# Values of two strided attention groups made in natural token order and reordered through HBM; mixture shares kept by token residue on 16 rows and spread over four banks

## The diff under test

The values of groups 1 and 2 are made together, in natural token order and 512 columns wide, before group 0 begins; they are stored to a scratch tensor in HBM, and each of the two groups loads its 256 columns with tokens of equal residue together. `stm` gets 128 rows of 128 columns, of which rows 32r to 32r+3 hold the tokens of residue r; `shares` is recorded at once instead of deferred. `weigh` is done in two halves of three tiles, ahead of the third and the fourth product of branch a (before: all six ahead of the first product of branch b), each half with twelve matmuls of 4 rows by 128 columns over four banks and four multiplications of 128x384. A normalization factor after the first feed-forward part is made for 4 token tiles instead of 8.

```diff
-        xt, ht = self.postnorm(lambda c: self.gh[:, 0, c:c + 1], ft, xt, 2, product, store, n=8)
+        xt, ht = self.postnorm(lambda c: self.gh[:, 0, c:c + 1], ft, xt, 2, product, store)
...
-        stm = tile([4, 6, T], RA + 62 * K)
+        stm = tile([128, 6, 128], RA + 62 * K)
         tb_t = self.load(tb[:], D["dil"], fr)
+        stm_z = (self.step("ones", dst=stm[:], t=fr), "d")
+        vn = tile([128, 4, 512], RA + 66 * K)
+        v_n = self.tokens_first("vb12", 512, 2, H, lambda t: vn[:, t, :], fr, by=(self.nv, self.nv_tok))
+        vst = self.load(D["values"].rearrange("(t p) c -> p t c", p=128), vn[:], v_n)
...
-            v_t = self.tokens_first(f"vb{g}", 256, 4, H, lambda t: vg[:, t, :], frg,
-                                    toks_of=lambda a, t, g=g: perm_tile(a, g, t),
-                                    by=(self.nv[:, 4 * (g > 0):4 * (g > 0) + 4], self.nv_tok))
+            if g == 0:
+                v_t = self.tokens_first("vb0", 256, 4, H, lambda t: vg[:, t, :], frg, by=(self.nv, self.nv_tok))
+            else:
+                v_t = self.load(vg[:], D["values"].rearrange("(l r) c -> l r c", r=4)[:, :, 256 * (g - 1):256 * g], frg, vst)
...
-                                  st=[perm_tile(stm[:, 2 * g + k_, :], g, t) for k_ in range(2)])
+                                  st=residues(stm, bk, g, t), st_t=stm_z)
...
-        fr0 = self.now()
-        wmin = tile([128, T], RA + 76 * K)[0:4, :]
+        wmin = tile([128, 128], RA + 65 * K)
         al = []
-
-        def shares():
-            n = self.step("shares", stm=stm, w=wmin, t=[stm_t, fr0])
-
-            def sums():
-                k = self.step("shares2", stm=stm, w=wmin, t=[(n, "a", g) for g in range(3)])
-                al.append((k, "d"))
-            self.turns.append(sums)
-        self.turns.append(shares)
+        n = self.step("shares", stm=stm, w=wmin, t=[stm_t, fr])
+
+        def sums(n=n):
+            k = self.step("shares2", stm=stm, w=wmin, t=[(n, "a", g) for g in range(3)])
+            al.append((k, "d"))
+        self.turns.append(sums)
...
-        def weigh():
-            two = Ring([tile([128, T], RA + (74 + 2 * n) * K) for n in range(2)])
-            two.free = [[fr], [fr, al]]
-            for c6 in range(6):
-                b, bank, bt = OB.take()
-                i, s, f = two.take()
-                n = self.step("weigh", c6=c6, stm=stm[:, 2 * (c6 // 2) + 1, :], al=al, bank=bank, bt=bt, s=s, f=f,
-                              o=obf[:, c6, :], ot=obf_t)
-                OB.give(b, (n, "d"))
-                wv = self.split(ob[:, 0, c6, :], ob[:, 1, c6, :], s[:], (n, "d"), fr)
-                two.give(i, *wv)
-                ob_t.append(wv)
+        weighed = [tile([128, 3, T], RA + (66 + 6 * i) * K) for i in range(2)]
+
+        def weigh(c0):
+
+            s = weighed[c0 // 3]
+            got = [OB.take() for r in range(4)]
+            n = self.step("weigh", cs=range(c0, c0 + 3), stm=stm, al=al, banks=[g[1] for g in got], bts=[g[2] for g in got],
+                          s=s, f=fr, o=obf[:, c0:c0 + 3, :], ot=obf_t)
+            for r in range(4):
+                OB.give(got[r][0], (n, "d", r))
+            for k in range(3):
+                ob_t.append(self.split(ob[:, 0, c0 + k, :], ob[:, 1, c0 + k, :], s[:, k, :], (n, "d", 3), fr))
...
-            ("gb", 0, [("brb", 0, list(range(6)))], lambda c: (ob[:, 0, c, :], ob[:, 1, c, :], ob_t[c]))], 4, before=weigh)
+            ("gb", 0, [("brb", 0, list(range(6)))], lambda c: (ob[:, 0, c, :], ob[:, 1, c, :], ob_t[c]))], 4,
+            hooks={(0, 0, 2): lambda: weigh(0), (0, 0, 3): lambda: weigh(3)})
...
+def residues(stm, bank, g, t):
+
+    src = bank[0:4, 0:256].rearrange("p (k c) -> p k c", k=2)
+    if g > 0:
+        return [(stm[32 * t:32 * t + 4, 2 * g:2 * g + 2, :], src)]
+    return [(stm[32 * r:32 * r + 4, 0:2, 32 * t:32 * t + 32], src[:, :, r:r + 125:4]) for r in range(4)]
...
         elif kind == "weigh":
-            e.wait_ge(s["bt"], s["al"], P.c_tok)
-            c = s["c6"] % 2
-            e.then_inc(pe.matmul(s["bank"][:], P.cn("sel")[0:4, c * 128:(c + 1) * 128], s["stm"], start=True, stop=True),
-                       "stats", (n, "pe"))
+            e.wait_ge(*s["bts"], s["al"], P.c_tok)
+            for k, c6 in enumerate(s["cs"]):
+                c = c6 % 2
+                for r in range(4):
+                    ins = pe.matmul(s["banks"][r][:, k * 128:(k + 1) * 128],
+                                    P.cn("sel")[32 * r:32 * r + 4, c * 128:(c + 1) * 128],
+                                    s["stm"][32 * r:32 * r + 4, 2 * (c6 // 2) + 1, :], start=True, stop=True)
+                    if k == 2:
+                        e.then_inc(ins, "stats", (n, "pe", r))
...
         elif kind == "weigh":
-            e.wait_ge((n, "pe"), s["f"], s["ot"])
-            vec(dve.tensor_tensor(s["s"][:], s["bank"][:], s["o"], ALU.mult), (n, "d"))
+            for r in range(4):
+                s4, o4 = (a.rearrange("p c (l r) -> p c l r", r=4)[:, :, :, r] for a in (s["s"][:], s["o"]))
+                e.wait_ge((n, "pe", r), s["f"], s["ot"])
+                vec(dve.tensor_tensor(s4, s["banks"][r][:, 0:384].rearrange("p (c l) -> p c l", c=3), o4, ALU.mult), (n, "d", r))
```

More of the change, by code:

```diff
@@ L923, in rope_tables, with merge @@
             self.rope_done.append(self.rope_tok[-1])
-    def merge(self, mg, fr, branches, group, before=None):
+    def merge(self, mg, fr, branches, group, hooks=None):
         toks = [None] * KC
@@ L943, in merge @@
             fetch(j + 3)
-            if before is not None and (m0, n, m) == (0, 1, 0):
-                before()
-                fr = self.now()
+            if hooks:
+                hooks.get((m0, n, m), lambda: None)()
+                if (m0, n, m) == (0, 1, 0):
+                    fr = self.now()
             gname, g0, parts, xs_ = branches[n]
@@ L1739, in scalar @@
             e.then_inc(act.copy(s["o"][1], s["obank"][:, 128:256]), "acts", (n, "o"))
-            e.wait_ge((n, "pe"))
-            act.copy(s["st"][0], s["bank"][0:4, 0:128])
-            e.then_inc(act.copy(s["st"][1], s["bank"][0:4, 128:256]), "acts", (n, "s"))
+            e.wait_ge((n, "pe"), s["st_t"])
+            for dst, src in s["st"]:
+                ins = act.copy(dst, src)
+            e.then_inc(ins, "acts", (n, "s"))
         elif kind == "shares":
@@ L1909, in vector @@
                 vec(ins, (n, "d"))
-        elif kind == "zero":
+        elif kind in ("zero", "ones"):
             e.wait_ge(s["t"])
-            vec(dve.memset(s["dst"], 0.0), (n, "d"))
+            vec(dve.memset(s["dst"], 1.0 if kind == "ones" else 0.0), (n, "d"))
         elif kind == "biased":
@@ L1919, in vector @@
             e.wait_ge(s["t"])
-            vec(dve.tensor_tensor(w, stm[:, 0, :], stm[:, 2, :], ALU.min), (n, "w"))
+            vec(dve.tensor_tensor(w[:], stm[:, 0, :], stm[:, 2, :], ALU.min), (n, "w"))
             e.wait_ge((n, "w"))
-            vec(dve.tensor_tensor(w, w, stm[:, 4, :], ALU.min), (n, "v"))
+            vec(dve.tensor_tensor(w[:], w[:], stm[:, 4, :], ALU.min), (n, "v"))
             e.wait_ge((n, "v"))
             for g in range(3):
-                vec(dve.tensor_tensor(stm[:, 2 * g, :], w, stm[:, 2 * g, :], ALU.subtract), (n, "d", g))
+                vec(dve.tensor_tensor(stm[:, 2 * g, :], w[:], stm[:, 2 * g, :], ALU.subtract), (n, "d", g))
         elif kind == "shares2":
@@ L1931, in vector @@
             e.wait_ge((n, "p"))
-            vec(dve.tensor_tensor(w, stm[:, 1, :], stm[:, 3, :], ALU.add), (n, "q"))
+            vec(dve.tensor_tensor(w[:], stm[:, 1, :], stm[:, 3, :], ALU.add), (n, "q"))
             e.wait_ge((n, "q"))
-            vec(dve.tensor_tensor(w, w, stm[:, 5, :], ALU.add), (n, "r"))
+            vec(dve.tensor_tensor(w[:], w[:], stm[:, 5, :], ALU.add), (n, "r"))
             e.wait_ge((n, "r"))
-            vec(dve.reciprocal(w, w), (n, "s"))
+            vec(dve.reciprocal(w[:], w[:]), (n, "s"))
             e.wait_ge((n, "s"))
             for g in range(3):
-                vec(dve.tensor_tensor(stm[:, 2 * g + 1, :], stm[:, 2 * g + 1, :], w, ALU.mult), (n, "d"))
+                vec(dve.tensor_tensor(stm[:, 2 * g + 1, :], stm[:, 2 * g + 1, :], w[:], ALU.mult), (n, "d"))
         elif kind == "weigh":
-            e.wait_ge((n, "pe"), s["f"], s["ot"])
-            vec(dve.tensor_tensor(s["s"][:], s["bank"][:], s["o"], ALU.mult), (n, "d"))
+            for r in range(4):
+                s4, o4 = (a.rearrange("p c (l r) -> p c l r", r=4)[:, :, :, r] for a in (s["s"][:], s["o"]))
+                e.wait_ge((n, "pe", r), s["f"], s["ot"])
+                vec(dve.tensor_tensor(s4, s["banks"][r][:, 0:384].rearrange("p (c l) -> p c l", c=3), o4, ALU.mult), (n, "d", r))
         elif kind == "gated":
@@ L2154, in build @@
     D["embeds"] = nc.dram_tensor("embed_scratch", [16, 128, T], F32).ap()
+    D["values"] = nc.dram_tensor("value_scratch", [T, 512], F32).ap()
```

(10 more changed lines are left out.)

## The computation

```python
def _dilated_mixture(q, k, v, slopes):
    shp = (B, T, NB_GROUPS, NB_HEADS_PER_GROUP, HEAD_DIM)      # T 512, 3 groups, 4 heads, 64
    q, k, v = q.reshape(shp), k.reshape(shp), v.reshape(shp)
    for g, (window, dilation) in enumerate(((128, 1), (512, 4), (2048, 16))):
        o, lse = _dilated_attention(q[:, :, g], k[:, :, g], v[:, :, g], dilation, window // (2 * dilation), sl)
        outs.append(o); lses.append(lse)
    alpha = jax.nn.softmax(jnp.stack(lses, axis=0), axis=0)
    o = jnp.stack(outs, axis=0) * alpha[..., None]
...
yb = _dilated_mixture(qb, kb, vb, slopes) @ w_branch_b
merged = sigmoid(gate_a) * (ya_heads @ w_branch_a) + sigmoid(gate_b) * yb
```

## The kernel as it stood

| | |
|---|---|
| time, median of 3 | 3294.0 us |
| the profiled execution's own time / its span | 3299.82 / 3298.0 us |
| TensorE matmuls busy | 3161.6 us, 96% of the span |
| TensorE weight loads busy | 2564.2 us, 78% |
| VectorE busy | 1737.7 us, 53% |
| ScalarE busy | 1217.9 us, 37% |
| mean granted TensorE clock | 0.984 |
| TensorE's share of the chain that ended last | 81% |

### Its profile

The page is one execution under the profiler, slowest core; times in us unless marked ns, Lnnn a source line. Parts: engine busy times, 40 slices in busy tenths (PEclk is TensorE's granted clock), DMA queues, the critical chain, the costliest instruction groups (busy, mean ns, idle before and its releaser), DMA issues.

```text
span 3298.0 us, 41066 instructions
## 1 busy us (share of the span) xinstructions
PE 3161.6 (96%) x15646; PEld 2564.2 (78%) x15646; DVE 1737.7 (53%) x3093; ACT 1217.9 (37%) x2249; POOL 291.3 (9%) x344
## 2 busy tenths in 40 slices
PE   8999999999999998999899999998999899999997
PEld 6888777796788887877768888887777777888886
DVE  6653445426565426555666555435556565555434
ACT  3322335334433233545452332223455353332222
POOL 1000020001100011111001100012101101100002
PEclk9999999998999999999999999999999999999999
DMA  4333282223423332223315322324223414332332
GB/s 137 113 101 112 83 173 87 78 66 108 132 90 98 98 109 94 84 89 118 106 39 173 102 97 95 102 90 139 81 73 103 139 46 130 129 100 92 97 102 90
DMA packets 105491, 337.60 MB, mean 102 GB/s; under 512 B 15018, under 2 KB 15545, under 8 KB 105168
## 3 DMA queue, kind: packets, MB, share of 16 engines
q1 hardware_dynamic: 86384, 273.95, 26.0%
q0 software_dynamic: 18912, 61.02, 6.1%
HBM read 297.19 MB, written 28.02 MB: 99 GB/s over the span
## 4 chain that ended last, share of the span: by engine, by line
PE 81%; ACT 6%; DVE 6%; issue 3%; DMA 3%; POOL 1%; SPq 0%; POOLq 0%; DVEq 0%; ACTq 0%
PE bk L1512 24%; PE bk L1514 23%; PE bk L1513 23%; ACT t L1727 2%; PE bk L1599 2%; PE bk L1577 2%; PE bk L1585 2%; DMA rpb_scratch<-t 1%; PE bk L1549 1%; PE bk L1551 1%; PE bk L1550 1%; ACT t L1675 1%; ACT t L1735 1%; PE bk L1562 1%; DVE t L1800 1%
## 5 line engine op out<-in xcount | busy, mean ns | idle before, releaser
L1512 PE MATMUL bk<-t,t 128*128 128x512 f32 x3808 | 1501.3, 394 | 65.5 <-DVE t L1800 20.0
L1514 PE MATMUL bk<-t,t 128*128 128x512 f32 x3808 | 1485.9, 390 | 0.0
L1513 PE MATMUL bk<-t,t 128*128 128x512 f32 x3808 | 1485.6, 390 | 0.0
L1512 PEld LDWEIGHTS bk<-t,t 128*128 128x128 f32 x3808 | 721.9, 190 | 244.4 <-issue 44.7
L1514 PEld LDWEIGHTS bk<-t,t 128*128 128x128 f32 x3808 | 721.6, 190 | 149.5
L1513 PEld LDWEIGHTS bk<-t,t 128*128 128x128 f32 x3808 | 722.5, 190 | 145.9 <-issue 1.7
L1800 DVE TENSOR_TENSOR t<-t,t 128x1024 fp32r<-128x1024 f32 (+3 forms) x540 | 620.4, 1167 | 401.8 <-ACT t L1675 400.8
L1675 ACT CAST t<-t 128x1024 fp32r<-128x1024 f32 (+3 forms) x540 | 513.3, 980 | 247.8 <-PE bk L1514 135.8
L1727 ACT ACTIVATE t<-t,t 128x128 f32<-128x128 f32 (+3 forms) x336 | 180.2, 537 | 130.1 <-DVE t L1877 129.3
L1718 ACT CAST t<-t 128x512 fp32r<-128x512 f32 x88 | 54.7, 622 | 443.5 <-DVE t L1864 443.5
L2100 POOL TENSOR_TENSOR t<-t,t 128x512 f32<-128x512 f32 x65 | 86.9, 1336 | 1428.6 <-ACT t L1705 1427.8
(11 more groups left out here) (162 smaller groups left out, 2152.3 us busy)
## 6 DMA issues: line engine op xcount, KB each, us to landing
t<-in_f_g SPq DMA_DIRECT2D x88, 512.0 KB, 4.3
t<-in_f_u SPq DMA_DIRECT2D x88, 512.0 KB, 3.5
t<-in_f_d SPq DMA_DIRECT2D x64, 512.0 KB, 4.3
t<-in_gate SPq DMA_DIRECT2D x48, 512.0 KB, 3.6
gate_scratch<-t POOLq DMA_DIRECT2D x64, 256.0 KB, 2.3
t<-gate_scratch POOLq DMA_DIRECT2D x64, 256.0 KB, 3.9
t<-in_f_d SPq DMA_DIRECT2D x32, 384.0 KB, 3.1
t<-in_wo SPq DMA_DIRECT2D x24, 512.0 KB, 3.6
```

The source lines that it names most:

```text
L1512: pe.matmul(o, wh, xh, start=start, stop=False)
L1513: pe.matmul(o, wh, xl, start=False, stop=False)
L1514: return pe.matmul(o, wl, xh, start=False, stop=stop)
```

## Forecast, written ahead of the run

TensorE was taken to bound the kernel nearly everywhere. From 3294 us, 22 us for the values and 12 us for the weighing were subtracted and 3 us given back, making 3263 us, range 3254 to 3273.

## On the chip

Faster: a run takes 1.0% less time than it did.

The kernel takes 3262.05 us, the median of four runs (3260.95 to 3262.28), against 3293.99 us (3293.82 to 3297.19): a ratio of 0.990 with a 95% interval of 0.9883 to 0.9917, 31.9 us less.

The account below looks back on a forecast made before the run.

Parts of the forecast that it names:

- 22 us for the values: Values of groups 1 and 2: 192 strided matmuls, about 44 us, become 96 of 512 columns, 22 us; gain 22 us.
- 12 us for the weighing: Between branch a's last product and branch b's: of 19 us TensorE loses, 6 to 8 should remain; gain 12 us.
- the 3 us to be given back: Attentions of groups 1 and 2: exposed key evacuation and first values waiting for a bank cost about 3 us.
- the loads of these tiles set the pace: Values of groups 1 and 2: loading strided stationary tiles paces 256-column matmuls, 0.222 to 0.233 us each against 0.116.
- The spreading matmuls: In the weighing: about 5 us, half of 10.6, at full clock, less if their row groups overlap.
- The waits for VectorE: In the weighing: VectorE's multiplications, splits and sums within four products hold TensorE up for 2 or 3 us.
- the shares, which the forecast had hidden behind the first products: In the weighing: share operations have a quarter of the elements and hide behind the first products; their reciprocal took 3.35 us.
- the first values would wait for a bank: Start of the values: they wait for a bank of the previous attention, part of about 3 us given back.
- The feared rival: Groups 1 and 2: late reordering loads hold the value matmuls over 17 us each, about 3300 us; chance of slower 0.03.

## Looking back

### Why the prediction was right

The forecast was 3263 us, in a range of 3254 to 3273; measured were 3262.05, against 3294.0 before. The two large terms were right, 22 us for the values and 12 us for the weighing. That the sum hit within 1 us is in part luck: inside the 12 us two errors of about 3 us cancelled, and the 3 us to be given back came out smaller.

- **The main cause: the loads of strided stationary tiles no longer set the pace of the values.** The values of attention groups 1 and 2 were made by 192 matmuls of 256 columns, each on a stationary tile of tokens taken with a stride of 4. The forecast said that the loads of these tiles set the pace (44 us), and that 96 matmuls of 512 columns on unstrided tiles would take 22 us. In the trace the old ones took 22.4 us in each of two groups and the new product 22.1 us: 22.7 us less. With this part alone and the old weighing the kernel took 21.0 us less than the one before in the same series of runs (3278.4 against 3299.4). The forecast did not part width from order, and order was not needed: with the wide product kept and its tiles still strided the product took 22.9 us, and the kernel was 32.7 us faster than before. Nor was width alone the only cure: group 0's 96 unstrided matmuls of 256 columns took 11.7 us, so two groups of them would take 23.3 us by this estimate, which no run tried. A strided load lasts 0.31 to 0.33 us in its row, an unstrided one 0.19; the first one paces a matmul of 256 columns (0.23 instead of 0.12 us), and almost vanishes under one of 512 columns, which takes 0.23 us itself.
  The Trainium skill, "SBUF — State Buffer", section "Door 1: The DMA port swizzle", says that SBUF is read at full rate within lines of 16 bytes and that each crossing to another line costs; a stride of four fp32 values crosses at every element. The loads of this case, 0.31 to 0.33 us strided against 0.19, agree with that.
- **The second cause: the weighing.** The shares of the three groups are spread by matmuls and multiplied into the attention's outputs. The forecast said that TensorE loses 19 us around this and would lose 6 to 8, 12 us less. The stretch of the merge and output product shrank by 11.9 us (119.6 to 107.7), and the same 107.7 us stood in the kernel that had this part alone; with the new values and the old weighing it was 118.5. Branch a's 48 matmuls take 10.9 us at 0.227 us each. Before, 27.8 us passed from the last statistics to branch b's first matmul, and its first 24 took 2.9 us too long at the low clock: 19.8 us beside the products. After, 20.8 us passed until branch b resumed, with nine of its matmuls (2.0 us) already done: 7.9 us beside the products.
- **Inside these 12 us two errors cancelled.** The spreading matmuls were put at 5 us, half of 10.6, "less if their row groups overlap". They took 1.9 us, at the same number of columns. Before, 12 passes of 512 columns took 10.6 us at half the clock, 0.86 ns a column if scaled to full clock; after, 48 passes of 128 columns took 0.31 ns a column, 2.8 times as fast. The row groups worked side by side: in the trace the four matmuls of a set start 7 ns apart, and the sets follow each other every 0.11 us. The 3.1 us saved over the forecast went into two other things. The waits for VectorE were put at 2 or 3 us and came to 4.0: 1.9 for the shares, which the forecast had hidden behind the first products, and 2.1 for a split. And a low clock from 754.5 to 758 us, which it had not counted, cost some 2 us.
- **What hiding is worth.** With the weighing moved back behind branch a's products, the merge stretch lost only 3.3 us. The other 8.6 of the 11.9 us come from three things together: shares of 128 columns instead of 512 (reciprocal 0.95 instead of 3.35 us), the spreading over four row groups and four banks, and share operations that start 1.3 us behind the last statistics instead of 2.9. How much belongs to each was not tried.
- **Given back: 3 us forecast, 2 us shown.** The forecast said that the attentions of groups 1 and 2 would be exposed to the evacuation of their keys (the copy out of the accumulator), and that the first values would wait for a bank. These attentions took 24.2 and 24.4 us, where they had taken 23.2 and 23.4 with a values product between key projection and first scores. The first scores now wait 0.7 us for the evacuated keys, and the 32 of them take 3.0 us instead of 2.0, that wait included. The wait for a bank did not come: the wide product began with no gap. Group 0 took 1.2 us more (34.1 against 32.9 us), but its attention took from 33.9 to 34.9 us in the four other kernels, one of them with the values as before; so that microsecond is not shown to be the change's.
- **Left out of the sum:** the normalization factor made for 4 token tiles instead of 8. Its eight matmuls of one column that fell away had strided stationary tiles and took 0.23 us each, like the 256-column ones: 1.9 us, the same effect as in the main cause. In the one pair of traces of the comparison the three groups begin 2.0 us sooner. In four other traces they begin at 569.3 to 570.2 us with either number of tiles, so that the kernel's time gains by it is not shown.

The feared rival, that the reordering loads land late and hold the attention, did not happen: they were issued at 656 and 703 us, landed within 5.4 us, and the attentions began at 675 and 721 us. But the trip through HBM brought little: made wide and strided, the values come out in the groups' order at once, and the kernel's median is as good within the scatter of its runs. By the traces it gives up 0.8 us in the product and 1.9 us of matmuls in the factor, less than those medians can tell.

### What to carry to other kernels

A load of a strided stationary tile costs much only where the matmul above it is shorter than the load: before reordering data to take the stride away, see if one wider product over the same stationary tiles covers it. When a spreading matmul has few rows, divide its columns over groups of rows at 32-row steps and let the groups write different banks. And price a placement apart from what comes with it: here hiding the work gave 3.3 us, and making it smaller and starting it sooner 8.6.

### What the runs showed of the hardware

- The pace of matmuls with strided stationary tiles (fp32, four apart) was 0.23 us for 1 column and for 256 columns, and 0.24 us for 512 columns; with unstrided ones it was 0.12 us for 1 and for 256 columns, and 0.23 us for 512.
- Four groups of 4 rows, each into a bank of its own, ran 2.8 times as fast per column as one group of 4 rows, with the latter scaled from half clock. Row groups and banks were not parted. The Trainium skill, "TensorE: Matmul & The Clock Gate", section "Why this matters for your kernels", gives 3.07 times for four tiles of 32 rows at 512 columns; with 128 columns and 4 rows in each, this case is near it.
- With the change, TensorE stood for 1.9 us, ran 0.95 us of spreading and some 0.6 us of products, and the granted clock fell to 0.50 at 754.5 us and was back at 758. Behind a second wait of 2.1 us in the same kernel it stayed at 1.00. In the kernel with the wide strided product it stayed at 1.00 behind the same first wait and fell at 768 us, behind a second one of 1.1 us. Before the change it fell towards the end of a wait of 5.4 us and was low for some 17 us, the 10.6 us of spreading among them; with the new weighing moved back behind branch a it fell behind a wait of 3.2 us, for some 10 us.
- One kernel's time moved by up to 10.6 us between eight runs (3295.2 to 3305.8), and its median was 3294.0 us in one series and 3299.4 in another. The stretch from the last statistics to the normalization repeated within 0.1 us in three kernels with the same weighing (107.7 to 107.8 us), but within 1.1 us in two with the old one (119.6 and 118.5). It told parts of 3 us apart that the medians could not.
